# A two-layer hybrid trunk: filter taps on both halves of the array, an earlier SiLU fetch, and a last projection that keeps its weights

## The edit

There are three changes. First, the third network layer writes its 64 rows twice, into partitions 0 to 63 and 64 to 127 (its weights, biases and frequencies are loaded twice), and w4 is loaded twice as well. VectorE then makes the sum in the lower and the difference in the upper half by one operation each, and the two tap matmuls use different 64-row halves of the array. Second, `silu_loads` issues the fetch of the SiLU inputs behind the scan when the first tile of the output norm is done, ahead of the fence. Third, the last projection loads its eight weight pieces once: the first five are converted into the space of `u_hi` and `u_lo`, which are no longer read, and the last three stay in the usual buffers. Tiles 0 and 1 use them as they stream; then tile 2 and tile 3 are computed one after the other, with both column halves each. The norm's end becomes (x - mean) * gain and then times 1/deviation plus bias, on VectorE, and the last tile is stored in two halves.

```diff
@@ -205,8 +205,25 @@
 
 def projecting(l):
 
-    if l == 0:
-        nets = {0: 0, 3: 1, 5: 2}
+    if l:
+        for n in range(2):
+            for q in range(4):
+                yield "out", n, q
+                if n == 0 and q == 0:
+                    yield "gb", 0, 0
+            yield "evac", 0, n
+            yield "part", 0, n
+            yield "part", 1, n
+        for i in range(2, LT):
+            for n in range(2):
+                yield "held", i, n
+                if i == 2 or n == 0:
+                    yield "end", 2 * i + n - 4, 0
+                yield "free", i, n
+                yield "part", i, n
+        yield "end", 3, 0
+        return
+    nets = {0: 0, 3: 1, 5: 2}
     for h in range(2):
         for n in range(2):
             for q in range(4):
@@ -214,30 +231,17 @@
                 at = 4 * n + q
                 if h == 0 and at == 0:
                     yield "gb", 0, 0
-                if l == 0 and h == 0 and at in nets:
+                if h == 0 and at in nets:
                     yield "net", nets[at], 0
-                if l == 0 and h == 0 and at == 1:
+                if h == 0 and at == 1:
                     yield "w4", 0, 0
-                if h and at < (3 if l == 0 else 2):
+                if h and at < 3:
                     yield "sum", at, 0
-                if h and 1 <= at < (4 if l == 0 else 3):
+                if h and 1 <= at < 4:
                     yield "nrm", at - 1, 0
-                if h and 2 <= at < (5 if l == 0 else 4):
+                if h and 2 <= at < 5:
                     yield "gain", at - 2, 0
             yield "evac", h, n
-            if l and h and n == 0:
-                yield "part", 2, 0
-                yield "part", 3, 0
-    if l:
-        yield "end", 2, 1
-        yield "part", 2, 1
-        yield "end", 3, 1
-        yield "nrm", 2, 0
-        yield "part", 3, 1
-        yield "nrm", 3, 0
-        yield "gain", 2, 0
-        yield "gain", 3, 0
-        yield "add", 3, 0
 
 
 def halves(l):
...
@@ -378,6 +384,17 @@
 
             return 6 * 512 + j * CTX if st else (4 + j) * 512
 
+        def rows_of(i):
+
+            return P if i == 2 else 64
+
+        def conv_slot(c):
+
+            x = c - OUT_AT
+            if 0 <= x < HELD:
+                return u_hi_flat[:, 1024 * x:1024 * x + 1024], u_lo_flat[:, 1024 * x:1024 * x + 1024]
+            return whi[:, c % CONV, :], wlo[:, c % CONV, :]
+
         def forward_at(st, m):
 
             return 0 if st or m else 4
...
@@ -419,13 +438,13 @@
 
 
         fz = net[0:33, 0:TOK]
-        farg = net[0:64, TOK:2 * TOK]
-        fk = net[0:64, 2 * TOK:3 * TOK]
+        farg = net[:, TOK:2 * TOK]
+        fk = net[:, 2 * TOK:3 * TOK]
         fmid = net[0:64, 3 * TOK:4 * TOK]
-        mlpw = net[0:64, 4 * TOK:4 * TOK + 192]
+        mlpw = net[0:64, 4 * TOK:4 * TOK + 256]
         oT_flat = oT[:, :, :].rearrange("p a b -> p (a b)")
-        fact = net[0:64, 4 * TOK + 192:5 * TOK + 192]
-        w4 = net[0:64, 5 * TOK + 192:5 * TOK + 192 + 2048]
+        fact = net[:, 4 * TOK + 256:5 * TOK + 256]
+        w4 = net[:, 5 * TOK + 256:5 * TOK + 256 + 2048]
         abT = oT_flat[0:16, 2048:2048 + TOK]
         m_buf = oT_flat[:, 0:2 * BW].rearrange("p (d w) -> p d w", d=2)
         g_gst = oT_flat[:, 2 * BW:4 * BW].rearrange("p (d w) -> p d w", d=2)
...
@@ -558,7 +576,8 @@
 
         def filter_inputs(l):
 
-            yield w4, A["hy_w4"][l]
+            for r in near:
+                yield w4[r, :], A["hy_w4"][l]
             yield hyb, A["hy_bias"][l]
             if l:
                 yield from latent_decays()
...
@@ -738,9 +757,12 @@
                 for i in range(tiles(l == 0)):
                     dst = A["h1"] if l == 0 else out
                     if l and i == LT - 1:
-                        sp.wait_ge(sems["wo_end"], 1)
-                    else:
-                        sp.wait_ge(sems["wo_out"], (NT if l else 0) + i + 1)
+                        for n in range(2):
+                            c = slice(512 * n, 512 * n + 512)
+                            sp.wait_ge(sems["wo_end"], n + 1)
+                            sp.dma_start(dst[P * i:P * i + P, c], acc_t[:, i, c]).then_inc(sems["st_h"], 16)
+                        continue
+                    sp.wait_ge(sems["wo_out"], (NT if l else 0) + i + 1)
                     sp.dma_start(dst[P * i:P * i + P, :], acc_t[:, i, :]).then_inc(sems["st_h"], 16)
 
             stored = [0]
@@ -754,14 +776,24 @@
                     sp.dma_start(logits[l, n, j, :, a:b], stage[:, u % 2, 0:b - a]).then_inc(gl_st[u % 2], 16)
                     stored[0] += 1
 
+            def stored_by(n):
+
+                for i in range(2):
+                    sp.wait_ge(gl_st[i], 16 * ((n + 1 - i) // 2))
+
+            def silu_loads(l):
+
+                sp.wait_ge(sems["on_x"], 2 * NT * l + 1)
+                stored_by(stored[0] - LAST_TILES * len(segs(l == 0)))
+                w = TOK if l == 0 else LAT
+                for j in range(SCAN_SILU[l]):
+                    sp.dma_start(sil_s[:, j, 0:w], logits[l, 0, KT + j, :, 0:w]).then_inc(sems["ld_c"], 16)
+
             def gate_loads(l, n):
 
-                for i in range(2):
-                    sp.wait_ge(gl_st[i], 16 * ((stored[0] + 1 - i) // 2))
+                stored_by(stored[0])
                 w = TOK if l == 0 else LAT
                 x = silu_ahead(l, n)
-                for j in range(x):
-                    sp.dma_start(sil_s[:, j, 0:w], logits[l, n, KT + j, :, 0:w]).then_inc(sems["ld_c"], 16)
                 for d in range(KT):
                     if d < WOVEN:
                         sp.dma_start(sg[:, d, 0:w], logits[l, n, d, :, 0:w]).then_inc(sg_ld[d // 4], 16)
@@ -770,10 +802,13 @@
 
             def layer_inputs(l):
                 load(fz, A["zT"], "ld_par")
-                load(mlpw, A["hy_mlp"][l], "ld_par")
+                load(mlpw[:, 0:192], A["hy_mlp"][l], "ld_par")
+                load(mlpw[:, 192:256], A["hy_mlp"][l][:, 128:192], "ld_par")
                 if l == 0:
                     load(craw[:, :, :], A["c2"], "ld_c")
-                load(par[:, :], A["par"][l], "ld_par")
+                load(par[:, 0:PAR_B], A["par"][l][:, 0:PAR_B], "ld_par")
+                for r in near:
+                    load(par[r, PAR_B:NPAR], A["par"][l][near[0], PAR_B:NPAR], "ld_par")
 
             def open_loads(l):
 
@@ -804,6 +839,7 @@
                 for j in (*range(5), *range(KT, KT + SCAN_SILU[l]), 5, 6):
                     pieces(1)
                     gate_stores(l, 0, j)
+                silu_loads(l)
                 fenced(f0 + 4)
                 gate_loads(l, 0)
                 fenced(f0 + 5)
...
@@ -1053,9 +1091,9 @@
                     i = 1 + t % 2
                     claim(2 * i, 2 * i + 1)
                     for e in range(2):
-                        c0 = (2 * o + e) * BW
-                        last = pe.matmul(ps[:, 2 * i + e, :], tokens_of(fact, t0 * P, nt, t), w4[:, c0:c0 + BW],
-                                         start=True, stop=True)
+                        c0 = 2 * o * BW
+                        last = pe.matmul(ps[:, 2 * i + e, :], tokens_of(fact[near[e], :], t0 * P, nt, t),
+                                         w4[near[e], c0:c0 + BW], start=True, stop=True)
                     ln.done(last, "f_h4")
                     lend("f_sd", 2 * i, 2 * i + 1)
 
...
@@ -1596,6 +1635,17 @@
                                            hi[:, kk * 512:(kk + 1) * 512], lo[:, kk * 512:(kk + 1) * 512],
                                            k == 0, k == KT - 1)
                         ln.done(last, "stream_used")
+                    if kind == "held":
+                        bank = out_bank(l, 1, b, a - 2)
+                        claim(bank)
+                        for k in range(KT):
+                            hi, lo = kept[4 * b + k // 2]
+                            c = slice(k % 2 * 512, k % 2 * 512 + 512)
+                            last = mm3(ps[:, bank, :], *mixed(k, slice(a * P, (a + 1) * P)), hi[:, c], lo[:, c],
+                                       k == 0, k == KT - 1)
+                        ln.done(last, "mg_br")
+                    if kind == "free":
+                        lend("wo_t", out_bank(l, 1, b, a - 2))
                     if kind == "evac":
                         for x in range(len(halves(l)[a])):
                             lend("wo_t", out_bank(l, a, b, x))
...
@@ -2275,36 +2327,46 @@
                 n = NT + i
                 dve.wait_ge(ht_ld[n % 3], 16 * (n // 3 + 1))
                 ln.own("wo_t")
-                step(stt(acc_t[:, i, c], htile[:, n % 3, c], ALPHA, acc_t[:, i, c], ALU.mult, ALU.add))
+                x = stt(acc_t[:, i, c], htile[:, n % 3, c], ALPHA, acc_t[:, i, c], ALU.mult, ALU.add)
+                ln.step(x, "wo_h" if b else "dve_step")
                 step(dve.bn_stats(wst[:, i, b, :], acc_t[:, i, c]))
                 if b:
```

(81 more changed lines are left out.)

## The program it belongs to

```python
u_x, gate_x = adaln_modulate(h_lat, mod_lat)
px = split_proj(u_x @ w_in[l])
...
h = jnp.sin(fr * (z @ w1 + b1))                 # the Hyena filter network, 64 wide
h = jnp.sin(fr * (h @ w2 + b2))
h = jnp.sin(fr * (h @ w3 + b3))
h = (h @ w4).reshape(n, HY_ORDER, 2, HY_W)      # the taps: forward and backward
h = h * jnp.exp(-t[:, None] * deltas)[:, None, None, :]
full = jnp.concatenate([h[:, :, 0], zeros, h[:0:-1, :, 1]], 0)
...
ya_x = gdn_output(ox, px['gdn_gate'], gdn_norm[l])       # rms_norm(o) * silu(gate)
...
proj = jnp.einsum('blnw,nwd->blnd', y, w_br)
out_x = jnp.sum(sigmoid(merge_logits) * proj, axis=-2) @ w_out     # [512, 1024] @ [1024, 1024]
new_lat = post_norm(h_lat, gate_x * out_x, ln_g[l], ln_b[l])       # norm(ALPHA*h + gate*out)*g + b
```

## Baseline

| quantity | value |
|---|---|
| time, median of 3 runs | 2847.44 us (2846.61 to 2858.37) |
| the profiled execution: its time | 2845.41 us |
| the profiled execution: its span | 2843.6 us |
| TensorE busy | 2685.3 us (94%) |
| VectorE / ScalarE / GpSimd busy | 1599.9 / 1016.6 / 583.2 us (56% / 36% / 21%) |
| chain that ended last | TensorE 74%, VectorE 15%, ScalarE 4%, issue 3%, DMA 2% |
| DMA | 254.07 MB, mean 89 GB/s, busiest in the first slice (258 GB/s) |

### Its profile

How to read it: one execution, slowest core, us unless ns; L and a number is a source line. 1 busy time by engine, 2 the same in 40 slices (tenths; PEclk the granted TensorE clock), 3 DMA queues, 4 the chain that set the end, 5 groups by cost and what they waited for, 6 DMA issues and landing times.

```text
span 2843.6 us, 50296 instructions
## 1 busy us (share of the span) xinstructions
PE 2685.3 (94%) x21222; PEld 2139.1 (75%) x21222; DVE 1599.9 (56%) x2792; ACT 1016.6 (36%) x1647; POOL 583.2 (21%) x240
## 2 busy tenths in 40 slices
PE   8899999999999999999999989899889999999997
PEld 2487778888888888887787438677778787887775
DVE  5746667527753443426747654667628645453856
ACT  0334444322322343224432234454433334423533
POOL 0022000220123211321124312200131231242035
PEclk9999999999999999999999999999999999999998
DMA  8411000332222112220134551100153331331034
GB/s 258 155 54 44 19 25 20 111 118 91 90 88 85 58 52 103 85 72 30 43 117 147 200 178 60 38 25 25 37 173 111 112 108 55 104 112 60 23 119 170
DMA packets 95533, 254.07 MB, mean 89 GB/s; under 512 B 10610, under 2 KB 28404, under 8 KB 94928
## 3 DMA queue, kind: packets, MB, share of 16 engines
q1 hardware_dynamic: 84618, 223.20, 23.3%
q10 hardware_dynamic: 10694, 27.67, 2.7%
HBM read 208.23 MB, written 35.26 MB: 86 GB/s over the span
## 4 chain that ended last, share of the span: by engine, by line
PE 74%; DVE 15%; ACT 4%; issue 3%; DMA 2%; ACTq 0%; SPq 0%; DVEq 0%; POOL 0%
PE ps L934 17%; PE ps L935 17%; PE ps L936 16%; PE ps L1520 4%; PE ps L942 4%; PE ps L1073 2%; PE ps L951 2%; PE ps L1547 2%; DVE t_gcv L2210 1%; PE ps L963 1%; PE ps L1530 1%; PE ps L1544 1%; PE ps L1119 1%; DVE t_acc L2202 1%; PE ps L1057 1%
## 5 line engine op out<-in xcount | busy, mean ns | idle before, releaser
L895 POOL TENSOR_TENSOR t_wlo<-t_raw,t_whi 128x1024 fp32r<-128x1024 f32 x230 | 568.9, 2476 | 2221.6 <-ACT t_whi L1641 2221.6
L934 PE MATMUL ps<-t_u_hi,t_whi 128*128 128x512 f32 (+1 forms) x2368 | 863.7, 365 | 16.9 <-issue 5.3
L935 PE MATMUL ps<-t_u_lo,t_whi 128*128 128x512 f32 (+1 forms) x2368 | 835.0, 353 | 0.3 <-issue 0.3
L936 PE MATMUL ps<-t_u_hi,t_wlo 128*128 128x512 f32 (+1 forms) x2368 | 831.0, 351 | 0.0
L1641 ACT ACTIVATE t_whi<-t_raw 128x1024 fp32r<-128x1024 f32 x248 | 262.2, 1057 | 820.3 <-PE ps L936 738.0
L934 PEld LDWEIGHTS ps<-t_u_hi,t_whi 128*128 128x128 f32 x2368 | 450.0, 190 | 90.3 <-issue 20.3
L936 PEld LDWEIGHTS ps<-t_u_hi,t_wlo 128*128 128x128 f32 x2368 | 448.3, 189 | 63.7
L935 PEld LDWEIGHTS ps<-t_u_lo,t_whi 128*128 128x128 f32 x2368 | 450.4, 190 | 56.8 <-issue 3.0
L2822 DVE TENSOR_REDUCE t_amx<-ps 128x1 f32<-128x768 f32 (+1 forms) x120 | 101.5, 846 | 150.5 <-PE ps L1520 149.9
L1712 ACT ACTIVATE t_grp<-ps 128x512 f32<-128x512 f32 (+2 forms) x236 | 104.0, 466 | 225.2 <-PE ps L951 104.0
L934 PE MATMUL ps<-t_b_hi,t_whi 128*128 128x512 f32 (+1 forms) x384 | 137.8, 359 | 9.4 <-DVE t_b_lo L2202 6.1
(11 more groups left out here) (284 smaller groups left out, 3874.4 us busy)
## 6 DMA issues: line engine op xcount, KB each, us to landing
t_raw<-in_w_in SPq DMA_DIRECT2D x184, 512.0 KB, 3.6
t_raw<-in_w_ada SPq DMA_DIRECT2D x48, 512.0 KB, 4.6
t_raw<-in_w_br SPq DMA_DIRECT2D x32, 512.0 KB, 3.8
t_raw<-in_w_out SPq DMA_DIRECT2D x32, 512.0 KB, 3.8
t_sg<-gate_logits SPq DMA_DIRECT2D x28, 384.0 KB, 4.8
hs<-t_hstage ACTq DMA_DIRECT2D x20, 512.0 KB, 3.8
t_hring<-hs SPq DMA_DIRECT2D x20, 512.0 KB, 5.6
t_prob<-t_pT ACTq DMA_DIRECT2D x56, 128.0 KB, 2.1
```

The source lines that it names most:

```text
L895: pool.tensor_tensor(wlo[:, c % CONV, :], raw[:, s % RAW, :], whi[:, c % CONV, :].bitcast(f32), ALU.subtract).then_inc(sems["w_ready"], 1)
L934: pe.matmul(o, lh, rh, start=first, stop=False)
L935: pe.matmul(o, lh, rl, start=False, stop=False)
L936: return pe.matmul(o, ll, rh, start=False, stop=last)
```

## Measured

The edit saved 0.78% of the run time.

The kernel after takes 2834.08 us (median of 11 runs, 2827.04 to 2844.39); the kernel before, run beside it, takes 2856.54 us (11 runs, 2846.61 to 2866.34). The ratio is 0.9922, with a 95% interval of 0.9907 to 0.9938: about 22 us faster. The forecast was 20 us less and 2827 us, counted from the 2847.44 us of three runs of before; the 11 runs of before here stand 9 us above those.

What follows compares the result with a forecast made beforehand. The prediction took VectorE to bound the end, with TensorE waiting at the merge and in the taps. End -10, fetch -6, taps -8 and loads +4 gave -20 us, so 2827 us, range 2815 to 2838 us.

Steps and rivals of the forecast that it cites:

- 10 us in all: End of the kernel: VectorE work behind the last matmul about 5 us in place of 12.6, 10 us off.
- about 2 us for this: Last projection: held weights spare TensorE its short waits for GpSimd, about 2 us.
- the fetch gives 6 us: Merge behind layer 1's scan: fetch ahead of the fence removes most of TensorE's 6.07 us idle time, 6 us.
- a tap falls from 2.03 to about 1.05 us: The 20 taps: four matmuls on two 64-row halves take half the time, about 1.05 us.
- 8 us of a possible 20: Taps: 20 us possible, 8 us counted, since they are interleaved with modulation weights for which TensorE already waits.
- 4 us for loads: Opening: about 2 us for three more load issues and about 2 us for the second copy of w4.
- the 7.92 us: Taps among modulation weights: TensorE was said to wait 7.92 us for weights at one place.
- The strongest case against the forecast: Starving opening: taps gain nothing, waits cost 32 us beside 4 us of loads, 2867 us; chance of slower 0.04.
- The sum: Whole kernel: -10 - 6 - 8 + 4 = -20 us, forecast 2827 us.

## Afterwards

### Why the prediction was right

The main cause of the 22 us is the last projection. Alone, the held weights, the whole tiles and the shorter norm took 2846.08 us against 2859.15 us, 12 us of the 22 (the interval is 6 to 18 us). The early fetch alone gave about 4 us (0.9985, with an interval of 0.9967 to 1.0003), the taps alone about 6 us (0.9979, 0.9960 to 0.9997), and the three multiply to the measured 0.9922.

- **Forecast: about 5 us of VectorE work behind the last matmul in place of 12.6, and 10 us in all.** The mechanism was right. VectorE had been behind at the end of the kernel before: it still had the sums of tiles 2 and 3, both norms and four wide operations to make. With the tiles made one after the other, only half a tile is left, 5.4 us of VectorE work, and the span ends 8.6 us after the last matmul in place of 16.0. TensorE no longer waits for GpSimd in the second half of the projection; the forecast had about 2 us for this, and in the trace of before it was 1.5 us. The stretch from the first matmul of the projection to the end went from 67.5 to 57.3 us where nothing disturbed it, which is the forecast 10 us.
- **What the forecast left out there.** In the trace of after the stretch took 62.9 us, because GpSimd's subtractions for the weights fell on VectorE's last splits of the input into high and low parts: operations of 0.42 and 0.69 us took 2.58 to 2.78 us, and TensorE stood idle for 4.36 us. Holding the fifth subtraction back until the splits were done gave 57.3 us. The unchanged projection shows such idle time in two of six traces; the changed one, whose conversions don't wait for a free buffer, shows it in all three traces without that hold (2.36 to 4.38 us).
- **Forecast: the fetch gives 6 us, as TensorE stands idle for 6.07 us at the merge.** This term was mis-sized. The idle time fell to 2.15 us, and the merge's stretch from 31.2 to 27.4 us, so 4 us. Another wait stood right behind: the one SiLU input that is computed there waits on ScalarE behind a weight piece that took 5.55 us to land, and its multiplication on VectorE then took 2.42 us in place of 0.69 us, beside a GpSimd subtraction.
- **Forecast: a tap falls from 2.03 to about 1.05 us, worth 8 us of a possible 20, less 4 us for loads.** A tap now takes 1.25 us by its timeline row, which showed 2.10 us before. The 8 us were set without a sum, and one reading under them was wrong: the 7.92 us at which TensorE was said to wait for weights are the time of one load from issue to landing, and TensorE itself stood idle for 2.36 us there, 3.6 us for all such weights of layer 0. That the net of 4 us came near the measured 6 us is therefore luck in part. In layer 1 the faster taps are worth 4 to 6.5 us: its opening takes 96.7 to 98.9 us in the five traces with such taps, and 102.5 to 103.9 us in the five without. In layer 0 no gain shows: TensorE has 6.8 us less work ahead of the first projection matmul, though at a granted clock of 0.92 in place of 0.97, and its idle time for weights rises from 3.6 to 14.6 us. With both halves in that layer alone the kernel took 1.0015 of before. The extra loads, forecast at 4 us, cost that or more: a second, unused load of w4 alone brings the first projection matmul 5 us later, the three small loads without it 4 to 5 us later, and all loads with the taps 4 to 8 us later. These are single traces, and the three without any extra load lie 3 us apart (131.9 to 134.9 us).
- **The strongest case against the forecast was an opening that starves.** It came in part, in layer 0 alone: two weight pieces took 11.83 and 17.84 us to land in the trace of after, and TensorE stood idle for 6.38 and 6.21 us behind them. It costs 8 us there, not the 36 us of that case, and layer 1's opening became 6 us shorter. The 7.92 us out of which that case was built are the same misread load time.

The sum was right, with a fetch that gives less than forecast and a projection that gives as much or a little more. Two things stay open. The four stretches of the two traces add up to only 7 us less, or 12 us without the collision, while many runs say 22 us. TensorE's granted clock averaged 0.980 over the 11 runs of after and 0.978 over 29 runs of before; within those 29, one thousandth of it goes with 2.7 us, so some 7 us of the 22 come with a higher clock, and no run here shows whether the change causes that. And what the taps of both layers are worth together is known from the times alone only as 1 to 11 us, its interval.

An estimate narrows the second. If the mean of each kernel's runs is moved to a clock of 0.978 with those 2.7 us per thousandth, the kernel before has 2856 to 2857 us in each of its three series of runs with a recorded clock, and the parts come out as 9 us for the projection, 4 us for the fetch, 6 us for the taps of both layers, 7 us for those of layer 1 alone, 1 us for those of layer 0 alone, and 17 us for the whole change. So the projection stays the largest part and the taps' gain lies in layer 1. The estimate leaves out what a part costs or gives by the clock itself, as in the opening of layer 0. It also explains a result that spoke against this: with layer 0's taps put back the kernel took 0.9948 of before, where the whole change took 0.9922, as if they had gained 7 us; at equal clock 1 to 2 us of that are left.

### What to carry to other kernels

At the end of a kernel, look at which engine still works when TensorE is done: here a last product ordered so that only half a tile is left for it was most of what paid 9 to 12 us, while the faster matmuls gave some 6 us. Before speeding up work that is interleaved with a weight stream, see which of the two ends last at that place; in the opening that was bound by loads, the faster taps showed no gain and their second copy of a weight cost time. The length of a load on the chain is not the time that an engine waits for it; that is the idle time in the engine's own rows. When a fetch is moved ahead, look for the wait right behind it, since that one sets what is gained.

### What the runs showed of the hardware

GpSimd can hold VectorE up. Operations of VectorE with both inputs in SBUF (0.69 us) and a cast from fp32 (0.42 us) took 2.58 to 2.78 us beside GpSimd subtractions of 2.5 to 2.8 us, and went back to 0.69 and 0.41 us when one of those was moved. The Trainium skill says this in "SBUF — State Buffer", section "Who interferes with whom": a VectorE instruction with two SBUF inputs contends with a GpSimd instruction that reads SBUF, and the one that comes second waits for the whole instruction of the other. The trace agrees for the operations with two inputs, which ended 0.5 us after the subtraction beside them.

Matmuls on the two 64-row halves run side by side: four of them took 1.25 us where the same four took 2.10 us in one half. The Trainium skill has in "TensorEngine Tiling (Array Packing)", section "Theoretical Speedup", up to twice the speed for a dimension of at most 64; here it is 1.7 times.

TensorE's clock stood at its lower level (1.2 in place of 2.4 GHz) in 18 to 24 short stretches of each trace. Some lie where TensorE had stood idle, as at the merge behind layer 1's scan in nine of the ten traces (2.15 to 6.54 us of idle time; the tenth had 1.37 us); others lie at different places in executions of the same instructions. In after, the idle 4.36 us in the last projection was followed by matmuls that began every 0.43 us in place of every 0.23 us, at a granted clock of 0.56 over 6.2 us.

Loads on different queues delay each other: with 512 KB more issued from ScalarE's queue, the sixth weight piece on SyncE's queue took 10.45 us to land, where it took 5.67 us in before. The Trainium skill has in "Trainium Kernel Development and Optimization", section "Key Constraints", that loads from the queues of SyncE, ScalarE and GpSimd run on the same 16 DMA engines and interleave; this agrees.
